# Convolution taps, output tiles and start-up loads put in another order in a two-block transformer kernel

## The diff under test

VectorE's `taps_on` calls in the middle of `mix1` are left out or made smaller, and the last ones stand behind the last head's softmax inverse. TensorE's `conv_sum(0)` moves from ahead of the output tiles to behind nine of them and the GLA group sum, `conv_sum(1)` further back, and the tiles of output unit 2 come ahead of those of unit 3. The GLA steps of VectorE and ScalarE come ahead of those of the convolution, and ScalarE takes the last projection unit out earlier. In the start-up VectorE copies the columns before the second modulation pair, ScalarE issues all its loads before its first activation, the rest of the constants is loaded there and not in the first feed-forward stage, and the bias rows are written from on-chip memory straight to DRAM, without the line in between; the fourth ring slot is then free when that write has ended.

```diff
@@ SyncE: ring, prologue, first feed-forward part, output stage
-                                     (q["line_out"], 16))[s])
+                                     (q["bias_out"], 16))[s])
...
                     stream(2)
+                    load(q["const_rest"], con[:, N_FIRST:], c[:, N_FIRST:N_RESIDENT])
+                    sp.wait_ge(q["pro_s"], 1)
+                    load(q["const_rest"], gate_w[112:128, :, :], a["gla_gate_w"].rearrange("l r c -> r l c"))
+
                     sp.wait_ge(*PRO.at(0, "line"))
-                    load(q["line_out"], line, bias_line[0:8, :])
+                    load(q["bias_out"], scratch.rearrange("r h c -> h r c"),
+                         bias_line[0:8, :].rearrange("h (o c) -> h o c", o=1).broadcast_to([8, P, 384]))
...
-                            if (st.i, j) == (0, 6):
-                                c = a["constants"]
-                                load(q["const_rest"], con[:, N_FIRST:], c[:, N_FIRST:N_RESIDENT])
-                                sp.wait_ge(q["pro_s"], 1)
-                                load(q["const_rest"], gate_w[112:128, :, :], a["gla_gate_w"].rearrange("l r c -> r l c"))
...
-                    if st.kind == "out" and st.mixer.kind == "mix1" and st.mixer.l == 0:
-                        sp.wait_ge(q["line_out"], 16)
-                        load(q["bias_out"], scratch.rearrange("r h c -> r (h c)"),
-                             line.rearrange("(o h) c -> o (h c)", o=1).broadcast_to([P, 8 * 384]))
@@ ScalarE: prologue
-                later = [name for name in ROWS if name not in FIRST_ROWS]
-                for name in later[:8]:
-                    load_row(load, q["rows_in"], name)
-                act.wait_ge(*PRO.at(0, "vec"))
-                f(silu_c[:, :], col("c", 0, KT), ACT.Silu).then_inc(q["c_ready"], 1)
-                for name in later[8:]:
-                    load_row(load, q["rows_in"], name)
+                for name in ROWS:
+                    if name not in FIRST_ROWS:
+                        load_row(load, q["rows_in"], name)
                 ... (the other small loads)
+                act.wait_ge(*PRO.at(0, "vec"))
+                f(silu_c[:, :], col("c", 0, KT), ACT.Silu).then_inc(q["c_ready"], 1)
@@ ScalarE: mix1
                 turned_out(6)
+                evict(us[12])
+                log_exp_tables()
                 ahead(st.out.units[0].pos)
                 turned_out(7)
-                act.wait_ge(q["conv_v"], 2 * l + 1)
-                f(conv_sq, conv_acc, ACT.Square).then_inc(q["conv_s"], 1)
                 act.wait_ge(q["gla_tokens"], l + 1)
                 square(st.gn + 4, ps[:, 5, :], m_sq)
                 high(3)
+                root(st.gn + 4, 3, HD, m_rs)
+                act.wait_ge(q["conv_v"], 2 * l + 1)
+                f(conv_sq, conv_acc, ACT.Square).then_inc(q["conv_s"], 1)
+                act.wait_ge(q["gla_out"], l + 1)
+                f(fhi[:, 6:8, :], m_t[:, 0, :], ACT.Copy).then_inc(q["gla_hi"], 1)
                 act.wait_ge(q["conv_mm"], 2 * l + 2)
...
-                root(st.gn + 4, 3, HD, m_rs)
-                evict(us[12])
...
-                act.wait_ge(q["gla_out"], l + 1)
-                f(fhi[:, 6:8, :], m_t[:, 0, :], ACT.Copy).then_inc(q["gla_hi"], 1)
@@ VectorE: prologue
                 first_columns(st)
+                other_columns(st)
                 ada_pair(2, 1)
-                other_columns(st)
@@ VectorE: mix1
                 rope(1)
-                taps_on(4)
...
                 rope(2)
-                taps_on(5)
...
                 keys_in()
-                taps_on(9)
                 maxima(3)
-                taps_on(3)
...
                 inverse(5)
-                taps_on(5)
...
                 inverse(6)
-                taps_on(5)
                 keep(1)
                 far()
-                taps_on(2 * CONV_K)
                 maxima(7)
+                taps_on(2)
                 inverse(7)
                 ahead(us[12].pos)
+                keep(2)
                 low(2)
-                keep(2)
+                taps_on(10)
+                ahead(st.out.units[0].pos)
+                taps_on(8)
+                low(3)
+                taps_on(2 * CONV_K)
+                (GLA: scaled, then gla_out)
                 dve.wait_ge(q["conv_mm"], 2 * l + 1)
                 dve.wait_ge(q["taps_v"], base + 2 * CONV_K)
                 stt(conv_acc, rows2(ps[:, 4, :]), -1.0 / HD, conv_acc, ALU.mult, ALU.add).then_inc(q["conv_v"], 1)
-                ahead(st.out.units[0].pos)
-                low(3)
+                (GLA: gla_lo)
...
-                (GLA: scaled, gla_out; after the convolution's low part, gla_lo)
@@ TensorE: mix1
                 gla_level(2)
-                conv_sum(0)
                 out(0, 0, 1)
                 values(6)
                 turn_head(7)
                 out(1, 0, 1)
                 gla_tokens()
+                out(2, 0, 1)
+                values(7)
                 out(0, 2)
-                values(7)
                 out(1, 2)
+                group_sum(st.gn + 4, 3, m_sq, block)
+                out(2, 2)
+                conv_sum(0)
+                out(0, 3)
+                out(1, 3)
+                out(2, 3)
+                out(3, 0, 1)
                 conv_sum(1)
-                out(0, 3)
-                group_sum(st.gn + 4, 3, m_sq, block)
-                out(1, 3)
-                out(3, 0, 1, 2, 3)
-                out(2, 0, 1, 2, 3)
+                out(3, 2, 3)
                 for n in range(4):
                     out(n, 6, 7)
                 for n in range(4):
                     out(n, 4, 5)
```

More of the change, by code:

```diff
@@ L277, in build @@
         ps = ctx.enter_context(nc.psum_tensor("ps", [P, 8, 512], F32))
-        line = nc.dram_tensor("bias_line", (8, 384), F32, kind="Internal").ap()
         scratch = nc.dram_tensor("bias_rows", (P, 8, 384), F32, kind="Internal").ap()
@@ L359, in build @@
         q = {n: sem(n) for n in (
-            "const_in const_rest mem_in token_in rows_first rows_in misc_in line_out bias_out aux_in "
+            "const_in const_rest mem_in token_in rows_first rows_in misc_in bias_out aux_in "
             "rows_turned misc_turned bias_mm vec_copied tok_turned tok_copied pro_v pro_s c_ready "
@@ L1824, in mix1 @@
                 inverse(6)
-                taps_on(5)
                 keep(1)
                 far()
-                taps_on(2 * CONV_K)
                 maxima(7)
+                taps_on(2)
                 inverse(7)
                 ahead(us[12].pos)
+                keep(2)
                 low(2)
-                keep(2)
+                taps_on(10)
[3 more added lines that the diff above has]
+                taps_on(2 * CONV_K)
+                g = st.gn + 4
+                scaled(g, ps[:, 5, :], col("gla_out_norm", l), m_t[:, 0, :], m_rs)
+                dve.wait_ge(q["gn_out"], g + 1)
+                dve.wait_ge(*bank_read(us[12]))
+                tt(rows2(m_t[:, 0, :]), rows2(m_t[:, 0, :]), c_r, ALU.mult).then_inc(q["gla_out"], 1)
                 dve.wait_ge(q["conv_mm"], 2 * l + 1)
@@ L1836, in mix1 @@
                 stt(conv_acc, rows2(ps[:, 4, :]), -1.0 / HD, conv_acc, ALU.mult, ALU.add).then_inc(q["conv_v"], 1)
-                ahead(st.out.units[0].pos)
-                low(3)
+                dve.wait_ge(q["gla_hi"], l + 1)
+                dve.wait_ge(q["gla_out"], l + 1)
+                tt(flo[:, 6:8, :], rows2(m_t[:, 0, :]), fhi[:, 6:8, :].bitcast(F32), ALU.subtract)\
+                    .then_inc(q["gla_lo"], 1)
                 dve.wait_ge(q["conv_v"], 2 * l + 1)
@@ L1844, in mix1 @@
                 m.then_inc(q["conv_v"], 1)
[L1845 to L1849, removed]
                 dve.wait_ge(q["conv_hi"], l + 1)
@@ L1852, in mix1 @@
                 tt(flo[:, 4:6, :], conv_y, fhi[:, 4:6, :].bitcast(F32), ALU.subtract).then_inc(q["conv_lo"], 1)
[L1853 to L1856, removed]
             def diff(st):
```

## The computation

```python
def _conformer_conv(u, w_dw, b_dw, gain, bias):
    a, g = jnp.split(u, 2, axis=-1)
    h = a * jax.nn.sigmoid(g)
    h = lax.conv_general_dilated(h, w_dw[:, None, :], (1,), [(CONV_KERNEL - 1, 0)], ...) + b_dw   # 31 taps, 256 channels
    hg = h.reshape(bsz, seq, CONV_GROUPS, ch // CONV_GROUPS)
    hg = _layernorm(hg, gain.reshape(CONV_GROUPS, -1), bias.reshape(CONV_GROUPS, -1))
    return jax.nn.silu(hg.reshape(bsz, seq, ch))

for l in range(DEPTH):                                   # first_block, DEPTH = 2
    mod = c_act @ ada_w[l] + ada_b[l]
    ...
    o_a = _merge_heads(_moba_attention(qa, ka, va))      # 8 heads
    o_b = _conformer_conv(b_u, conv_w[l], conv_b[l], conv_norm_g[l], conv_norm_b[l])
    o_c = _gla(...)
    o_c = _merge_heads(_rmsnorm(o_c, gla_out_norm[l])) * jax.nn.silu(c_r)
    mixed = jnp.concatenate([o_a, o_b, o_c], axis=-1) @ mix_w_out[l]
    x = x + gt2[:, None, :] * mixed
```

## Baseline

| | before |
|---|---|
| median of 3 runs | 2768.5 us (2764.59 to 2769.94) |
| profiled execution, time | 2768.5 us |
| its span in the trace | 2766.7 us |
| TensorE busy | 2675.3 us, 97% |
| VectorE busy | 1858.0 us, 67% |
| ScalarE busy | 1351.1 us, 49% |
| first output tiles of the first mixer begin | 378.07 us |
| two output tiles in a row (TensorE, six matmuls each) begin | 391.16 and 391.84 us |
| DMA share of 377 to 407 us | 0.00 |

### Profiler output for the unedited kernel

The page is one execution under the profiler, slowest core; times in us unless marked ns, Lnnn a source line. Parts: engine busy times, 40 slices in busy tenths (PEclk is TensorE's granted clock), DMA queues, the critical chain, the costliest instruction groups (busy, mean ns, idle before and its releaser), DMA issues.

```text
span 2766.7 us, 52842 instructions
## 1 busy us (share of the span) xinstructions
PE 2675.3 (97%) x22247; PEld 2602.5 (94%) x22247; DVE 1858.0 (67%) x2525; ACT 1351.1 (49%) x1611; POOL 3.5 (0%) x7
## 2 busy tenths in 40 slices
PE   6899999999999999999999999999999999999998
PEld 5899889999998899999999989999999999999998
DVE  5878967787789555675565776565665555765564
ACT  4334654344356544564544636544555444655443
POOL 0000000000000000000000000000000000000000
PEclk8899999999999999999999999999999999999999
DMA  6998518988974265745265634355654456643553
GB/s 213 321 295 283 191 62 279 285 272 285 298 256 157 76 209 187 230 137 181 93 208 193 207 115 145 107 183 198 212 189 146 146 196 219 193 150 109 178 196 106
DMA packets 457928, 533.06 MB, mean 193 GB/s; under 512 B 9895, under 2 KB 434081, under 8 KB 457633
## 3 DMA queue, kind: packets, MB, share of 16 engines
q1 hardware_dynamic: 456468, 530.12, 58.4%
q10 hardware_dynamic: 1293, 0.65, 0.1%
HBM read 529.68 MB, written 2.63 MB: 192 GB/s over the span
## 4 chain that ended last, share of the span: by engine, by line
PE 85%; DVE 5%; DMA 4%; issue 3%; ACT 2%; SPq 1%; DVEq 0%; ACTq 0%
PE ps L2238 14%; PE ps L2069 13%; PE ps L2070 12%; PE ps L2071 12%; PE ps L2087 8%; PE ps L2726 6%; DMA work<-in_ada_w 4%; DVE work L1367 2%; PE ps L2533 2%; PE ps L2535 2%; PE ps L2534 2%; PE ps L2424 2%; PE ps L2272 2%; PE ps L2060 1%; PE ps L2195 1%
## 5 line engine op out<-in xcount | busy, mean ns | idle before, releaser
L1263 DVE TENSOR_TENSOR wlo<-raw,whi 128x2048 fp32r<-128x2048 f32 (+1 forms) x514 | 976.4, 1919 | 375.0 <-ACT whi L793 374.8
L793 ACT ACTIVATE whi<-raw 128x2048 fp32r<-128x2048 f32 (+1 forms) x514 | 826.9, 1615 | 426.3 <-PE ps L2071 161.6
L2069 PE MATMUL ps<-hhi,whi 128*128 128x256 f32 x1824 | 518.0, 284 | 9.4 <-issue 6.7
L2070 PE MATMUL ps<-hlo,whi 128*128 128x256 f32 x1824 | 508.0, 278 | 0.0
L2071 PE MATMUL ps<-hhi,wlo 128*128 128x256 f32 x1824 | 507.3, 278 | 0.0
L2069 PE MATMUL ps<-parts_f,whi 128*128 128x256 f32 x1344 | 372.6, 277 | 8.0 <-issue 8.0
L2070 PE MATMUL ps<-parts_f,whi 128*128 128x256 f32 x1344 | 371.5, 276 | 0.0
L2071 PE MATMUL ps<-parts_f,wlo 128*128 128x256 f32 x1344 | 371.2, 276 | 0.0
L2238 PE MATMUL ps<-ghi,whi 128*128 128x256 f32 x1280 | 356.5, 278 | 9.6 <-DVE wlo L1263 9.5
L2069 PEld LDWEIGHTS ps<-hhi,whi 128*128 128x128 f32 x1824 | 346.0, 190 | 19.3 <-issue 19.1
L2238 PE MATMUL ps<-glo,whi 128*128 128x256 f32 x1280 | 355.9, 278 | 0.0
(11 more groups left out here) (300 smaller groups left out, 4555.2 us busy)
## 6 DMA issues: line engine op xcount, KB each, us to landing
raw<-in_ffn_w_in SPq DMA_DIRECT2D x88, 1024.0 KB, 10.6
raw<-in_ffn_w_gu SPq DMA_DIRECT2D x88, 1024.0 KB, 5.1
work<-in_ada_w SPq DMA_DIRECT2D x72, 1024.0 KB, 8.9
raw<-in_ffn_w_out SPq DMA_DIRECT2D x88, 512.0 KB, 5.8
raw<-in_ffn_w_down SPq DMA_DIRECT2D x88, 512.0 KB, 5.4
raw<-in_ca_w_kv SPq DMA_DIRECT2D x32, 1024.0 KB, 5.5
raw<-in_mix_w_in SPq DMA_DIRECT2D x24, 1024.0 KB, 5.5
raw<-in_da_w_in SPq DMA_DIRECT2D x24, 1024.0 KB, 5.8
```

The source lines that it names most:

```text
L793: f(whi[:, s, 0:size], raw[:, s, 0:size], ACT.Copy).then_inc(hi_done[s], 1)
L1263: tt(wlo[:, s, 0:size], raw[:, s, 0:size], whi[:, s, 0:size].bitcast(F32), ALU.subtract).then_inc(lo_done[s], 1)
L2069: mm(dst, wh, xh, start=first, stop=False)
L2070: mm(dst, wh, xl, start=False, stop=False)
```

## Timing with the edit

The edit cost 0.81% of the run time.

The changed kernel took 2790.58 us (2787.45 to 2792.73, four runs) against 2766.89 us of the kernel before in the same session: ratio 1.0081, 95% interval 1.0068 to 1.0093, so it is slower by 23.7 us. The profiled execution took 2786.83 us, its span in the trace is 2785.0 us, 18.3 us over that of before. TensorE is busy for as long as before (2675.4 us), so by this sum the difference is time in which it stands.

What follows compares the result with a forecast made beforehand. The prediction took TensorE to set the end in both mixer stages. From 2768.5 us it added 14.6 for the tails and subtracted 1.6 for the start-up, giving 2781.5, stated as 2780 us, 8 in 10 between 2771 and 2787.

Steps and rivals of the forecast that it cites:

- Taking VectorE's work out of the middle frees nothing: Mid-mixer, both mixers: TensorE busy for all of a 57 us stretch, so moving out about 33 VectorE taps gains nothing.
- The tail costs 7.3 us per layer, as a wait at the first convolution sum: Mixer end: VectorE's taps end near 396 us, TensorE arrives about 388.6 and waits about 7.3; two layers cost 14.6 us.
- The convolution's later steps (mean, variance, SiLU, low part) fit behind the remaining output tiles: Mixer end: chain done near 405.5 us, behind eight and eight output tiles, so the wait neither grows nor is won back.
- The constants and the bias rows move into idle stretches, nothing gained and nothing lost: Constants and bias rows: loads moved to where DMA engines stand idle, before their ring slot is wanted; counted as zero.
- The start-up gains 1.6 us: Prologue: earlier column copies remove TensorE's 1.1 us wait for bias columns; slightly earlier small loads may give 0.5 more.

## Afterwards

### Why the prediction was wrong in size and right in its main cause

The change made the kernel 23.7 us slower. The main cause is the convolution work that VectorE now does at the end of each mixer: with the taps alone put back in the middle the kernel took 2775.3 us and not 2790.6, 15.3 us less. The second cause, which the prediction had at zero, is the direct store of the bias rows, 1.5 MB written to DRAM in the start-up from eight partitions of on-chip memory: with the old way, by a 12 KB line in DRAM, alone put back the kernel took 2779.8 us, 10.8 us less. What is left of the change gains 4.0 us: with both put back it took 2763.4 us, against 2767.5 for the kernel before in that session.

- *Taking VectorE's work out of the middle frees nothing.* Right. TensorE was busy for all of a 57 us stretch there before and after, while VectorE's busy time fell from 50.0 to 36.9 us.
- *The tail costs 7.3 us per layer, as a wait at the first convolution sum.* Right in mechanism and nearly in sum: 14.6 us were forecast, and putting the taps back took 15.3 us away. But the wait itself was 5.75 us, not 7.3. Counted from the mixer's start, VectorE ended the taps when the forecast said (118.9 us; 118.8 forecast), but TensorE reached the sum 1.8 us later (113.2; 111.4 forecast), 0.6 us of it in a wait ahead for a low part. What the prediction left out came back behind the wait: TensorE had stood for 5.75 us, and its granted clock over the next 4 us averaged 0.58, close to the lower level of 1.2 GHz. The first sum took 2.08 us where the second, at a granted clock of 1.00, took 1.02; 1.5 us went there. By TensorE: Matmul & The Clock Gate in the Trainium skill, section "What's actually happening", an engine that has been idle falls to 1.2 GHz and comes back with activity, which agrees with these rows. That the sum still came near is in part luck, since the shorter wait and the slower clock nearly cancel.
- *The convolution's later steps (mean, variance, SiLU, low part) fit behind the remaining output tiles.* Right: they end at 412.3 us, and from the second sum at 406.3 us TensorE's tiles run on without a wait to the last one at 419.2 us.
- *The constants and the bias rows move into idle stretches, nothing gained and nothing lost.* This is the step that failed. It was true of the constants: with the store put back and the constants still loaded early, the first feed-forward part took 221.6 us against 222.0 before. For the bias rows the DMA engines were indeed idle before, but the prediction gave the store no length. It ran at about 50 GB/s with four to five tenths of the engines busy, and its pieces started from 43.8 to 73.5 us. The weight unit issued at 50.1 us shared the engines with it: half of its pieces started by 57 us, the others only from 68 us on, and it landed 27.7 us after its issue, where it took 4.9 us before. ScalarE waited 16.9 us for it and TensorE 13.3 us behind ScalarE and VectorE. The first feed-forward part grew by 10.0 us. That the fourth ring slot was not yet wanted was the wrong test: that weight unit goes into another slot and was issued on time, and the store held up its transfer.
- *The start-up gains 1.6 us.* The sign was right, the size too small: TensorE reached the first feed-forward part 2.6 to 5.6 us earlier in six traces with the new start-up, and the kernel with taps and store put back was 4.0 us faster than before (interval 1.9 to 7.2). The 1.1 us wait did go. In the two traces first compared, 64 small products after it also took 9.73 us and not 11.71, at a granted clock of 0.73 and not 0.60. Whether this belongs to the new order is not shown.

The forecast was 2780 us, with 8 chances in 10 for 2771 to 2787, and 2790.6 came: its sum was 14.6 lost less 1.6 gained, 13 us. The runs show 15.3 and 10.8 lost less 4.0 gained, 22 us, near the 23.7 us measured. The missing term is the store.

The store is slow by its form, not by its size or its queue. With the same rows written at the same early place from a line in DRAM the first feed-forward part took 220.9 us, no longer than the 222.0 us of the kernel before, and the kernel 2780.4 us (ratio 1.0058 to the kernel before), against 2779.8 (ratio 1.0045) with the rows written in a later stage. The same slow store issued from ScalarE's queue, and not from the one that carries the weights, cost as much: 2788.5 us. Two places of the Trainium skill bear on it. SBUF — State Buffer, section "Door 1: The DMA port swizzle", gives 27.6 GB/s for partitions 0 to 3, which share one port; partitions 0 to 7 reach two, so about 55 GB/s is an estimate from that page, and the trace's 47 to 54 GB/s agrees. DMA: Bandwidth & Descriptors, section "Rules for kernel authors", says that a transfer whose outermost dimension is c, below sixteen, runs on at most c engines; here c is eight, and the trace's busy share of 0.4 to 0.5 of sixteen engines agrees. Which of the two sets the 50 GB/s is not shown by these runs; that half of the weight unit passed at once fits a store that keeps half of the engines.

### What to carry to other kernels

Where the profile shows TensorE busy throughout a stretch, work taken from another engine there gains nothing, and the same work put at the stage's end is paid in full once TensorE's stock of independent tiles runs out; count both engines' work to the point where they meet, and add the slower clock behind the stand (here 1.5 us behind 5.75 us). Whether an idle DMA stretch has room for a transfer is told by the transfer's own source and shape, not by the rate of the weight loads: here 1.5 MB took some 30 us in one form and landed 8.4 us after its issue in another. Ask of a transfer not only who waits for it, but which others share the engines while it runs.

### What the hardware showed that was not expected

- A store of 1.5 MB from eight partitions, repeated over 128 rows, ran at about 50 GB/s where weight loads reach 350 GB/s. A weight unit issued meanwhile got half of its pieces through at once and the other half only as the store ended: it landed after 27.7 us and not 4.9. Moving the store to ScalarE's queue left that at 25.3 us, and TensorE's longest wait at 10.5 us.
- The clock cost of a 5.75 us stand of TensorE was about 1.5 us, with the granted clock at 0.58 on average over the 4 us after it.
